# Start of a two-block forward pass: squares before the first weight splits, splits placed between activation pairs, small loads on another queue

### Which function is being tuned?

```python
def rms_norm(x, g):
    xf = x.astype(jnp.float32)
    y = xf * lax.rsqrt(jnp.mean(xf * xf, axis=-1, keepdims=True) + NORM_EPS)
    return (y * g.astype(jnp.float32)).astype(x.dtype)

def first_block(x, ...):
    a = rms_norm(x, norm_mix_pre)          # (256, 2048)
    z = a @ w_in                           # (2048, 4656)
    u, g_lru, q, kc, vc, ksel, vsel, kw, vw, gts = split(z)
    y_lru = rglru_mixer(u, g_lru, conv_w, conv_b, lru_wa, lru_ba, lru_wx, lru_bx, lru_lambda)
    y_nsa = nsa_mixer(q, kc, vc, ksel, vsel, kw, vw, gts, cmp_pe, cmp_w1, cmp_w2, rel_bias)
    ...                                    # output product, MLP, gated embedding

def reference(...):
    return second_block(first_block(x, ...), ...)   # mLSTM + S5 mixer, expert lookup, final norm
```

### Which lines change?

ScalarE no longer splits weights or issues small loads ahead of the squares. Unit 0 is split right after the root, unit 1 after the first four pairs of x, unit 2 after the last four. The seven small loads are issued by SyncE ahead of its load of unit 4, which first waits until unit 0 is split. In `ahead(n)` units up to n + SPLITS - 1 are split (SPLITS is 3), so `ahead(1 - SPLITS)` is unit 0 alone.

```diff
 def scaled_split(src, dst, gain, n, at=0, gain_at=0):        # VectorE
...
-    scalar=col(gain, i + j), in1=rstd[:, :],
+    scalar=col(gain, gain_at + i + j), in1=rstd[:, :],
...
 # VectorE
-            ahead(0)
             v.wait_ge(params_in, 32)
             for piece in x_in:
                 v.wait_ge(piece, 16)
             root(8, D)
-            scaled_split(h, x2, "norm_mix_pre", KT)
+            ahead(1 - SPLITS)
+            scaled_split(h[:, 0:8, :], x2, "norm_mix_pre", 8)
+            ahead(2 - SPLITS)
+            scaled_split(h[:, 8:16, :], x2, "norm_mix_pre", 8, 8, 8)
...
 # ScalarE
             for i in range(4):
                 a.dma_start(flat(h[:, 4 * i:4 * i + 4, :]), A["x"][...]).then_inc(x_in[i], 16)
-            ahead(0)
-            a.dma_start(tab[0:NBUCKET], A["rel_bias"]).then_inc(small_in, 16)
-            a.dma_start(hot_cmp, A["hot_cmp"]).then_inc(small_in, 16)
-            a.dma_start(hot_rel, A["hot_rel"]).then_inc(small_in, 16)
-            a.dma_start(pe_cmp, A["cmp_pe"]).then_inc(small_in, 16)
-            a.dma_start(w2_cmp, A["cmp_w2"]).then_inc(small_in, 16)
-            a.wait_ge(pads_made, 1)
-            for g in range(2):
-                a.dma_start(lru_w[...], A["lru_w"][g]).then_inc(lru_in, 16)
             a.wait_ge(params_in, 32)
             for i in range(0, KT, 2):
                 a.wait_ge(x_in[i // 4], 16)
                 square(flat(h[:, i:i + 2, :]))
             root()
-            high_parts(x2, KT)
+            ahead(1 - SPLITS)
+            high_parts(x2, 8)
+            ahead(2 - SPLITS)
+            high_parts(x2, 8, 8)
...
 # SyncE, in the loop over units, ahead of the load of unit n
+                if n == SLOTS:
+                    s.dma_start(tab[0:NBUCKET], A["rel_bias"]).then_inc(small_in, 16)
+                    ...                                  # hot_cmp, hot_rel, pe_cmp, w2_cmp
+                    s.wait_ge(pads_made, 1)
+                    for g in range(2):
+                        s.dma_start(lru_w[...], A["lru_w"][g]).then_inc(lru_in, 16)
```

More of the change, by code:

```diff
@@ L1056, in low_part, with scaled_split @@
                                 ALU.subtract).then_inc(*up(al_made))
-            def scaled_split(src, dst, gain, n, at=0):
+            def scaled_split(src, dst, gain, n, at=0, gain_at=0):
                 first = pairs_out[0]
@@ L1911, in scalar_program @@
                 a.dma_start(flat(h[:, 4 * i:4 * i + 4, :]), A["x"][:, 4 * i * SEQ:(4 * i + 4) * SEQ]).then_inc(x_in[i], 16)
-            ahead(0)
-            a.dma_start(tab[0:NBUCKET], A["rel_bias"]).then_inc(small_in, 16)
-            a.dma_start(hot_cmp, A["hot_cmp"]).then_inc(small_in, 16)
-            a.dma_start(hot_rel, A["hot_rel"]).then_inc(small_in, 16)
-            a.dma_start(pe_cmp, A["cmp_pe"]).then_inc(small_in, 16)
-            a.dma_start(w2_cmp, A["cmp_w2"]).then_inc(small_in, 16)
-            a.wait_ge(pads_made, 1)
-            for g in range(2):
-                a.dma_start(lru_w[g * 64:g * 64 + 64, :, :, g * 64:g * 64 + 64], A["lru_w"][g]).then_inc(lru_in, 16)
             a.wait_ge(params_in, 32)
@@ L2490, in sync_program @@
                     s.dma_start(scratch, rel.unsqueeze(1).broadcast_to([NH, 8, 384])).then_inc(rel_stored, 16)
+                if n == SLOTS:
+                    s.dma_start(tab[0:NBUCKET], A["rel_bias"]).then_inc(small_in, 16)
+                    s.dma_start(hot_cmp, A["hot_cmp"]).then_inc(small_in, 16)
+                    s.dma_start(hot_rel, A["hot_rel"]).then_inc(small_in, 16)
+                    s.dma_start(pe_cmp, A["cmp_pe"]).then_inc(small_in, 16)
+                    s.dma_start(w2_cmp, A["cmp_w2"]).then_inc(small_in, 16)
+                    s.wait_ge(pads_made, 1)
+                    for g in range(2):
+                        s.dma_start(lru_w[g * 64:g * 64 + 64, :, :, g * 64:g * 64 + 64], A["lru_w"][g]).then_inc(lru_in, 16)
                 b = n - g_kv[1].units[-1]
```

### Where does the old version spend its time?

The page is one execution under the profiler, slowest core; times in us unless marked ns, Lnnn a source line. Parts: engine busy times, 40 slices in busy tenths (PEclk is TensorE's granted clock), DMA queues, the critical chain, the costliest instruction groups (busy, mean ns, idle before and its releaser), DMA issues.

```text
span 3654.4 us, 51513 instructions
## 1 busy us (share of the span) xinstructions
PE 3379.7 (92%) x21172; PEld 3013.3 (82%) x21172; DVE 2317.9 (63%) x3139; ACT 1614.8 (44%) x2086; POOL 210.9 (6%) x125
## 2 busy tenths in 40 slices
PE   6997879999999988877787899999999999999997
PEld 6997767888888887866777888888888888888886
DVE  4564546654565455789844779987655566666664
ACT  3553434444444444443343344444444444444443
POOL 0000100000000000445400000000000000000000
PEclk9998999999999999988899999999999999999999
DMA  5553124555555553422323456666777767777663
GB/s 165 153 178 109 58 93 142 188 185 185 189 190 184 179 160 125 133 93 93 105 83 110 144 185 208 197 222 226 233 236 231 249 235 239 232 236 234 229 201 130
DMA packets 211394, 636.64 MB, mean 174 GB/s; under 512 B 36886, under 2 KB 55991, under 8 KB 208951
## 3 DMA queue, kind: packets, MB, share of 16 engines
q1 hardware_dynamic: 192256, 611.01, 51.3%
q10 hardware_dynamic: 18904, 22.34, 1.9%
HBM read 597.41 MB, written 35.85 MB: 173 GB/s over the span
## 4 chain that ended last, share of the span: by engine, by line
PE 79%; DVE 14%; ACT 4%; issue 1%; DMA 1%; ACTq 0%; DVEq 0%; SPq 0%
PE psum L485 79%; DVE w_lo L1033 3%; ACT w_hi L1862 1%; DVE mixers L1427 1%; DVE mixers L1532 1%; DVE mixers L1509 1%; DVE xs L1066 1%; ACT mixers L2039 1%; DVE x L1055 1%; DVE mixers L1514 1%; DVE rstd L1049 0%; ACT sq L1875 0%; DVE routing L1726 0%; PE psum L489 0%; DVE mixers L1494 0%
## 5 line engine op out<-in xcount | busy, mean ns | idle before, releaser
L485 PE MATMUL psum<-x,w_hi 128*128 128x256 f32 (+2 forms) x8256 | 2253.2, 346 | 128.4 <-DVE w_lo L1033 61.3
L1033 DVE TENSOR_TENSOR w_lo<-raw,w_hi 128x1024 fp32r<-128x1024 f32 x1050 | 1324.9, 1263 | 1122.3 <-ACT w_hi L1862 1121.0
L1862 ACT ACTIVATE w_hi<-raw 128x1024 fp32r<-128x1024 f32 x1050 | 1109.3, 1058 | 1519.6 <-PE psum L485 1492.6
L485 PE MATMUL psum<-x,w_lo 128*128 128x256 f32 x6176 | 1755.8, 284 | 0.0
L485 PEld LDWEIGHTS psum<-x,w_hi 128*128 128x128 f32 (+1 forms) x8256 | 1451.0, 194 | 335.9 <-DVE w_lo L1033 69.8
L485 PEld LDWEIGHTS psum<-x,w_lo 128*128 128x128 f32 x6176 | 1191.7, 193 | 0.6
L485 PE MATMUL psum<-mlp_hidden,w_hi 128*128 128x512 f32 x1024 | 363.5, 398 | 0.0
L485 PE MATMUL psum<-expert_hidden,w_hi 128*128 128x512 f32 x1024 | 361.9, 397 | 0.0
L485 PE MATMUL psum<-mlp_hidden,w_lo 128*128 128x256 f32 x1024 | 288.2, 281 | 0.0
L485 PE MATMUL psum<-expert_hidden,w_lo 128*128 128x256 f32 x1024 | 288.2, 281 | 0.0
L485 PEld LDWEIGHTS psum<-expert_hidden,w_hi 128*128 128x128 f32 x1024 | 192.2, 188 | 47.5
(11 more groups left out here) (294 smaller groups left out, 2108.8 us busy)
## 6 DMA issues: line engine op xcount, KB each, us to landing
raw<-in_mlp_w SPq DMA_DIRECT2D x256, 512.0 KB, 3.5
raw<-in_peer_u SPq DMA_DIRECT2D x256, 512.0 KB, 4.2
raw<-in_peer_v SPq DMA_DIRECT2D x256, 512.0 KB, 4.2
raw<-in_w_in SPq DMA_DIRECT2D x128, 512.0 KB, 3.6
raw<-in_w_out SPq DMA_DIRECT2D x64, 512.0 KB, 3.5
raw<-in_ple_gate SPq DMA_DIRECT2D x32, 512.0 KB, 3.9
raw<-in_wq SPq DMA_DIRECT2D x32, 512.0 KB, 3.5
scratch_gelu<-expert_gelu SPq DMA_DIRECT2D x64, 256.0 KB, 2.3
```

Source lines behind the costliest of these rows:

```text
L485: return t.matmul(o, l, r, start=start, stop=stop)
L1033: v.tensor_tensor(lo, raw[:, m % SLOTS, 0:units[m][1]], hi.bitcast(F32), ALU.subtract).then_inc(*up(lo_made))
L1862: a.activation(halves_of(m)[0], raw[:, m % SLOTS, 0:units[m][1]], ACT.Copy).then_inc(*up(hi_made))
```

### What were the times without the change?

| | us |
|---|---|
| time, median of 3 (lowest to highest) | 3653.8 (3653.53 to 3656.64) |
| time of the profiled execution | 3656.53 |
| span of its trace | 3654.4 |
| TensorE matmuls busy | 3379.7 (92%) |
| VectorE busy | 2317.9 (63%) |
| ScalarE busy | 1614.8 (44%) |
| TensorE share of the chain that ended last | 79% |
| ScalarE: first weight split starts | 16.03 |
| ScalarE: issues of the small loads | 19.09 to 23.87 |
| ScalarE: first square starts | 23.97 |
| VectorE: the scaling of x starts | 37.22 |

### Faster or slower?

Run time stayed within half a per cent, down by 0.29%.

| us | before | changed |
|---|---|---|
| median time, first comparison (6 runs each) | 3653.77 (3652.77 to 3657.52) | 3643.49 (3640.86 to 3650.5) |
| median time, second comparison (22 and 6 runs) | 3654.43 (3648.88 to 3658.31) | 3641.8 (3639.58 to 3643.7) |
| span of the first trace | 3654.4 | 3648.7 |
| span of the second trace | 3658.3 | 3641.1 |

The changed kernel is faster: ratio 0.9971, 95% interval 0.9962 to 0.9981, in the first comparison, and 0.9966 (0.9953 to 0.9978) in the second. That is 10.3 and 12.6 us by the medians.

A forecast was written before the change was run, and what follows sets the result against it. Bound: a serial startup path, then TensorE without a break. Sums 15.3 us earlier, less two low parts and the cut, gave 12.4; less unit 2, 11.5; less 1 for the clock, 10.5: 3653.8 - 10.5 = 3643.3 us, range 3639 to 3648.

The forecast's parts named there:

- Sums earlier by 15.3 us: Startup, sums of squares of x: start at about 9 us, take 9.56 as before, end near 19 instead of 34.3.
- Two low parts of 1.23 us and 0.4 us for the cut come back: VectorE, behind the root: low parts of units 0 and 1 and the emptied pipeline leave the last pair 12.4 us earlier.
- Unit 2 costs another 0.9 us: VectorE, after the last pair of x: unit 2's split takes 1.23 us, of which TensorE hides about 0.3.
- the forecast of 11.5 us at this point: Startup, after unit 2's split: the gain claimed before the charge for TensorE's clock, 11.5 us.
- The small loads on SyncE do no harm: SyncE, ahead of unit 4: they delay unit 4, but it is needed some 20 us after they can start.
- From 48.78 us on TensorE has no break, so only the startup changes: Behind the startup: the chain is TensorE unbroken from 48.78 us, with a serial path ahead of it.
- 1 us for the clock in the startup: TensorE while x is split: another gap may bring full clock one unit later; 1 us charged as a mean.
- The strongest way to the other side: TensorE: half clock well into the stream, two added dips costing 13.8 us, about 3656 us; slower by over 0.2%: 0.03.

### Why was the prediction right, and which of its terms were off?

**The main cause.** The sums of squares of x no longer wait on ScalarE for the first weights and for the issue of the small loads. They start at 8.74 us and not at 24.74, and end 16.3 us earlier (17.97 for 34.30). Part of it is given back, since splitting the first weights (units 0 to 2 of 512 KB each) now stands in the serial path of VectorE. From the first square to the bias copy (the copy of the bias table out of PSUM, the first mark behind the startup) the changed kernel takes 70.8 us, and 67.7 before (91.7 - 24.0): 3.1 us, made of 3.4 behind the sums (60.8 for 57.4) less 0.3 by which the sums were shorter. 16.0 - 3.1 = 12.9 us is the lead behind the startup in the first trace, 11.2 in the second, and the medians fell by 10.3 and 12.6 us. With the small loads moved alone the startup was only 3.4 us shorter than before (the squares still waited for the weights and started at 20.2); with the squares put first and the small loads left on ScalarE, ahead of them, it was 8.9 shorter. The two make 12.3 of the 12.9: the place of the squares ahead of the weight splits is most of the gain, and the small loads are the rest. This division is read from the startups of single traces. In the whole time the kernel with the small loads left on ScalarE had a median of 3642.89 us and the changed kernel 3641.8 in the same comparison, with ranges that overlap, so what the move of the small loads adds to the time is not shown.

**Sums earlier by 15.3 us.** The prediction let them start at about 9 and take 9.56 us, as before. They started at 8.74 and took 9.23: 16.3 us earlier. Right in mechanism, 1.0 us short. The start hangs on the landing of x, and on the load of a function table of 1.28 us that now follows it: 8.74 and 9.65 in two traces of the same kernel. The 9.56 us were no fixed term either: 9.23 and 10.00 in these two traces, by how long the first products ran at half pace (3.06 and 4.95 us).

**Two low parts of 1.23 us and 0.4 us for the cut come back.** Between root and scaling the low part showed 1.09 us, and the scaling with its cut took 35.94 - 21.97 = 14.0 us for 49.52 - 37.22 = 12.3 before, so 1.7 us for the second low part and the cut, where 1.63 was charged. The last pair was ready 13.6 us earlier; 12.4 was forecast, and of the difference of 1.2 us 1.0 is that of the sums.

**Unit 2 costs another 0.9 us.** It cost 13.6 - 12.9 = 0.7. So the forecast of 11.5 us at this point was 1.4 us too low for the first trace, and about right for the second (11.2 at the bias copy). That the splits are placed one by one brings nothing: with all three in one piece behind the root the stretch from the end of the sums to the bias copy took 60.7 us, beside 60.8 and 60.9, as VectorE works through the same list.

**The small loads on SyncE do no harm.** True: they are issued at 21.97 to 25.7 us, and behind 37.48 TensorE has no break up to 110 us. What the prediction did not see is what they would have done elsewhere: beside x and the first weights they made a unit land in 10.6 us and not in 5.7. With the loads left there this delay cost little, as it was hidden but for about 0.6 us; their issues, which held up the first square by 2.8 us, cost more.

**From 48.78 us on TensorE has no break, so only the startup changes.** The row of the kernel before that this was read from reaches to 110 us. Behind that TensorE does stop (in the kernel before it was busy for 4.79 of the 10 us from 300 to 310), and the lead changes there too: over the whole run the time is the startup's lead and what single executions won and lost behind it.

**1 us for the clock in the startup.** This is the term that missed, in place and in size. While x is split the mean clock was much as before (0.66 over 10.5 us, for 0.71 over 10.6), and TensorE had to wait for VectorE there in any case. It had full clock again from 35.7 us on, ahead of unit 2 (the granted clock is the third number from the end):

```profile
32.40:35.70 3.30, 3.30 (x14) 2.98 (x15) 3.16 (x7) 1.75 (x3) 0.00 (x0) 0.50 0.57 225
...
37.48:78.80 41.32, 41.32 (x339) 40.55 (x339) 20.93 (x19) 15.88 (x15) 0.00 (x0) 1.00 0.58 192
```

From unit 2 to the bias copy the lead stayed at 12.9 us, so the term measured nothing. The late return to full clock that it stood for did come with the small loads left on ScalarE, where TensorE was at 1.2 GHz until 41.9 us, into unit 2, and the lead fell by 0.6 us more than in the changed kernel. The differences of the first trace lay far behind. At the bias tables TensorE ran at 1.2 GHz for 6.7 us and not for 13.5 as before, and the lead grew by 3.1 us. Then it ran at 1.2 GHz from 274.8 to 312.2 us, where the kernel before had 2.4 GHz up to about 305, and the lead fell by 5.9 us net; and between 2650 and 2900 it made 1417 products and not 1444, another 5.6 us. The strongest way to the other side that the prediction named, a shift that adds dips of the clock, thus did occur, once in four traces that have the squares first and in none of three that have them behind the splits. The change does not fix it there: a second trace of the same kernel had neither loss and a span of 3641.1, and a second trace of the kernel before had the slower pace as well. Whether the change makes such a fall more likely is not shown by so few traces. The Trainium skill (TensorE: Matmul & The Clock Gate, Part 1) states that the slow clock is the default, released by activity, and that where a kernel leaves it differs from run to run. The traces agree: the slow pace of the first products held until 11.8 us in one trace of the changed kernel and until 14.6 in the other, and at the bias tables the clock came back after 6.7 us and after 13.5. They show as much for a fall: the same 0.9 us of idle time, at 271 and at 276 us, was followed by 0.50 in the first trace and by 1.00 in the second.

That the median of 3643.49 us lies so close to the forecast of 3643.3 is partly chance. By its startup as measured (a lead of 12.9 us) the forecast would have been 3640.9 us: the gain of the sums was forecast 1.0 us too low and that of the rest of the startup about 0.4, and the 1 us for the clock was not found. The median of the first comparison lies 2.6 us above that, and its profiled execution, the slowest of the six, shows losses of this size behind the startup. The six times reach from 3640.86 to 3650.5, and the six of the second comparison have their median at 3641.8.

### What carries over to other kernels?

In a list that an engine takes in order, put ahead of the first long dependent chain only what that chain needs: here the squares started 16 us late, behind weights and issues that they did not use. Work moved out of the way must go where the engine that carries it is idle; put into the serial path it came back at nearly its full price (3.4 us for three low parts of 1.23), however it was cut up. Before a span of one trace is believed, take the same instructions in both traces and read where the lead changes: 12.9 us behind the startup had become 5.8 at the end by things that a second trace did not show.

### What did the runs show of the hardware that was not expected?

- TensorE's first products of a launch came at half the pace of the later ones, for 3.06 us in one trace of the changed kernel and 4.95 in the other, while the clock column listed 1.00.
- The slow stretch at the bias tables, with TensorE busy throughout at a granted 0.50, lasted 6.7 us in one execution of the changed kernel and 13.5 in the other.
- At the same granted clock of 1.00 the same stream of products ran at two steady paces: 1444 or 1417 in 250 us (2650 to 2900), for both kernels. A product onto 512 columns was listed with 391 ns on average in the one and 399 in the other. What sets the pace was not found.
- A short idle time of TensorE (0.9 us, at 271 and at 276 us) was followed by 1.2 GHz from 274.8 to 312.2 us in one of two executions of the same kernel, and by no such fall in the other, nor in the five traces of the other kernels.
- Loads on another queue slow bulk loads: 512 KB of weights landed in 10.6 us beside the small loads and in 5.7 without. Whether their bytes or the number of their pieces did it was not separated.
- x in four pieces, issued at 1.6 us in the same way, let the first square start at 7.97, 8.88 and 9.32 us in three traces of two kernels with the same order up to there.
